# Weight units asked for earlier and the last two down tiles of a block taken together in an eight-core encoder trunk

## The diff under test

The spin matmuls are dropped, the first six tiles are normed, turned and copied in another order and on other engines, and the first weight units are asked for at other points. From z part 20 on two weight units are asked for in each step, where one was asked for from part 21; in up stage a the steps with two are 10 to 13, not 12 to 19. In both down stages (of the last layer only the first) the last two tiles run together, unit by unit, and the norms that follow them are moved into the next stage.

```diff
-UP_TWO = (12, 13, 14, 15, 16, 17, 18, 19)
+UP_TWO = (10, 11, 12, 13)
...
+            def down_two(us, ks):
+
+                l = us[0][0]
+                blk, src, base = ("a", act_a, 0) if us[0][2] < 8 else ("b", act_b, HB)
+                for u, k in zip(us, ks):
+                    pairs_of[u] = k
+                    own(2 * k, D_POST, u)
+                    own(2 * k + 1, D_POST, u)
+                for ui in range(NPAIR // 2):
+                    q = unit_no(l, "d" + blk, ui)
+                    pe.wait_ge(W_IN[W_SLOT[q]], q)
+                    w = wslot[W_SLOT[q]]
+                    for u, k in zip(us, ks):
+                        a, p = tile_col(u[2])
+                        for kt in (2 * ui, 2 * ui + 1):
+                            pe.wait_ge(P_GATE, (l, blk, kt))
+                            for hf in range(2):
+                                c0 = kt % 2 * D + hf * 512
+                                m = pe.i.matmul(bank(2 * k + hf, 0, 512), src[kt].ap(a - base, a - base + p),
+                                                w.ap(c0, c0 + 512), start=kt == 0, stop=kt == NPAIR - 1)
+                        if ui == NPAIR // 2 - 1:
+                            m.then_inc(O_MM.h, O_MM.up(u))
+                            release[q] = (O_MM, u)
+                        elif u == us[1]:
+                            m.then_inc(D_UNIT.h, D_UNIT.up(q))
+                            release[q] = (D_UNIT, q)
...
-            pe.wait_ge(D_INIT, "spin")
             for t in range(3):
-                spin(WARM[t])
                 turn(("i", 0, t), t + 1)
-            spin(WARM[3])
+            turn(("i", 0, 3), 2)
...
-                    if l == 0 and 6 <= p < 10:
+                    if l == 0 and 4 <= p < 8:
                         weights(1)
-                    if p > 20:
-                        weights(1)
+                    if p >= 20:
+                        weights(2)
...
-                weights(1)
                 for i in range(NPAIR):
...
                 root((l, "d", DA_TILES[-2]), "post")
-                weights(4)
-                root((l, "d", DA_TILES[-2]), "pre")
-                weights(5)
                 root((l, "d", DA_TILES[-1]), "post")
-                weights(2)
-                root((l, "d", DA_TILES[-1]), "pre")
+                weights(1)
                 for i in range(NPAIR):
+                    if i == 2:
+                        root((l, "d", DA_TILES[-2]), "pre")
+                        root((l, "d", DA_TILES[-1]), "pre")
+                    weights(1)
                     gate(l, "b", i)
-                    weights(1)
```

More of the change, by code:

```diff
@@ L151 @@
 TURNED = 8
-WARM = (24, 4, 5, 14)
 NU = 78
@@ L202, in late_squares @@
         return [("i", 0, t) for t in INIT_STEPS.get(p, ())]
-    return [(l - 1, "d", 15)] if p == 5 else []
+    return [(l - 1, "d", DB_TILES[p - 6])] if p in (4, 5) else []
 def late_norms(l, p):
@@ L223, in norm_order @@
         us += [(l, "o", t) for t in range(NT)]
-        us += [(l, "d", t) for t in DA_TILES + DB_TILES[:-1]]
-    return us + [(L - 1, "d", DB_TILES[-1])]
+        us += [(l, "d", t) for t in DA_TILES + DB_TILES[:-2]]
+    return us + [(L - 1, "d", t) for t in DB_TILES[-2:]]
 NORMS = norm_order()
@@ L485, in copied @@
         def copied(u):
-            return (A_HT, u) if u[2] in (1, 2, 4, 5) else (D_HT, u)
+            return (A_HT, u) if u[2] in (1, 3, 5) else (D_HT, u)
         def turned(u):
@@ L567, in turn @@
                 m.then_inc(T_MM.h, T_MM.up(u))
-            def spin(n):
-                for _ in range(n):
-                    pe.i.matmul(bank(0, 0, 368), ones128.ap(0, 128), sqp[1].ap(0, 368), start=True, stop=True)
             def z_product(l, p, m):
@@ L731, in run_pe @@
                     if l == 0 and p == 0:
-                        turn(("i", 0, 3), 2)
                         turn(("i", 0, 4), 3)
                     z_product(l, p, 2)
+                    if l == 0 and p == 0:
+                        turn(("i", 0, 5), 2)
                     if p >= 2:
@@ L739, in run_pe @@
                         pool_mix(l, p - 1)
-                    if l == 0 and p == 0:
-                        turn(("i", 0, 5), 2)
                     for u in out_tile(l, p):
@@ L753, in run_pe @@
                         turn_of += 1
-                for t in DA_TILES:
-                    down_product((l, "d", t), UP_PAIRS[turn_of % 4], t == DA_TILES[-1])
+                for t in DA_TILES[:-2]:
+                    down_product((l, "d", t), UP_PAIRS[turn_of % 4], False)
                     turn_of += 1
+                down_two([(l, "d", t) for t in DA_TILES[-2:]], [UP_PAIRS[(turn_of + k) % 4] for k in range(2)])
                 for i in range(NPAIR):
@@ L759, in run_pe @@
                     up_product_b(l, i, 1)
[L760 to L764, removed]
+                for t, k in zip(DB_TILES[:-2], DB_PAIRS):
+                    down_product((l, "d", t), k, False)
+                if l + 1 < L:
+                    down_two([(l, "d", t) for t in DB_TILES[-2:]], DB_PAIRS[-2:])
+                else:
+                    down_product((l, "d", DB_TILES[-2]), DB_PAIRS[-2], False)
+                    last_product(LAST, DB_PAIRS[-1])
         ua_pair = {}
@@ L936, in run_act @@
             act.i.activation(out=b_cst[:, 195:196], in_=epsv.ap(0, 1), func=AF.Square)
-            for t in range(FIRST - 2):
+            for t in range(4):
                 squares_pre(("i", 0, t))
             turned_copy(("i", 0, 1), 2)
-            turned_copy(("i", 0, 2), 3)
             squares_pre(("i", 0, 4))
+            squares_pre(("i", 0, 5))
+            turned_copy(("i", 0, 3), 2)
             for l in range(L):
@@ L950, in run_act @@
                     if l == 0 and p == 0:
-                        squares_pre(("i", 0, 5))
-                        turned_copy(("i", 0, 4), 3)
                         turned_copy(("i", 0, 5), 2)
@@ L988, in run_act @@
                         sample_in((l, "o", 16))
-                for t in DA_TILES[:-1]:
+                for t in DA_TILES[:-2]:
                     squares_post((l, "d", t))
                     squares_pre((l, "d", t))
+                squares_post((l, "d", DA_TILES[-2]))
                 squares_post((l, "d", DA_TILES[-1]))
                 for i in range(NPAIR):
[L994 to L997, removed]
+                    for t_ in range(2):
+                        up_taps_b(l, i, t_)
+                        if i == 1:
+                            squares_pre((l, "d", DA_TILES[t_ - 2]))
                     silu(l, "b", i)
-                for t in DB_TILES[:-1]:
+                for t in DB_TILES[:-2]:
                     squares_post((l, "d", t))
                     squares_pre((l, "d", t))
+                squares_post((l, "d", DB_TILES[-2]))
+                if l == L - 1:
+                    squares_pre((l, "d", DB_TILES[-2]))
                 squares_post((l, "d", DB_TILES[-1]))
@@ L1168, in run_dve @@
             dve.i.memset(ones128.ap(0, 128), 1.0 / 128)
-            dve.i.memset(sqp[1].ap(0, 368), 0.0).then_inc(D_INIT.h, D_INIT.up("spin"))
             dve.i.memset(ident.ap(0, 128), 1.0).then_inc(D_INIT.h, D_INIT.up("id"))
@@ L1185, in run_dve @@
             pre_norm(("i", 0, 0))
+            turned_copy(("i", 0, 0), 1)
             pre_norm(("i", 0, 1))
             pre_norm(("i", 0, 2))
-            turned_copy(("i", 0, 0), 1)
             pre_norm(("i", 0, 3))
+            turned_copy(("i", 0, 2), 3)
             pre_norm(("i", 0, 4))
-            turned_copy(("i", 0, 3), 2)
             pre_norm(("i", 0, 5))
+            turned_copy(("i", 0, 4), 3)
             v3 = b_vec[:, :].rearrange("p (l c) -> p l c", l=L)
@@ L1202, in run_dve @@
                 for p in range(NPART):
+                    if p == 22:
+                        head_norm(l, p - 3, 1)
+                        head_norm(l, p - 3, 0)
                     if p:
@@ L1206, in run_dve @@
                         pooling(l, p - 1)
-                    if p >= 3:
+                    if p >= 3 and p != 22:
                         head_norm(l, p - 3, 1)
@@ L1213, in run_dve @@
                     gated_u(l, p)
-                    if l and p == 1:
-                        residual((l - 1, "d", DB_TILES[-1]))
+                    if l and p in (1, 2):
+                        residual((l - 1, "d", DB_TILES[p - 3]))
                     if p:
@@ L1253, in run_dve @@
                     pre_norm((l, "d", t))
+                post_gain((l, "d", DA_TILES[-2]))
                 post_gain((l, "d", DA_TILES[-1]))
-                residual((l, "d", DA_TILES[-1]))
                 for i in range(NPAIR):
[L1257 to L1261, removed]
+                    for t_ in range(2):
+                        up_older_taps_b(l, i, t_)
+                        if i == 0:
+                            residual((l, "d", DA_TILES[t_ - 2]))
+                        if i == 2:
```

(55 more changed lines are left out.)

## The computation

```python
h = rmsnorm(x, g_pre_mix)
z = h @ w_in                                   # 1024 -> 2048: [v | B | C | u]
ya = einsum(pooled(v) - v, pool_mix) * pool_scale     # trailing means over 2, 4, 8, 16 rows
yb = B * causal_dwconv(C * u, conv_w)
mix = concat(head_rmsnorm(ya), head_rmsnorm(yb)) @ w_out
x = x + rmsnorm(mix, g_post_mix)
h = rmsnorm(x, g_pre_ffn)
g, v = split(causal_dwconv(h @ w_up, ffn_conv_w))     # 1024 -> 2 * 2816
x = x + rmsnorm((silu(g) * v) @ w_down, g_post_ffn)
```

## Where the time went without the edit

| quantity | before |
|---|---|
| median of three runs | 2709.69 us (2678.3 to 2795.88) |
| profiled execution | 2685.83 us, span 2684.0 us, core 2 |
| spans of the other seven cores | 2665.7 to 2668.8 us |
| TensorE busy | 2638.0 us, 98% |
| VectorE, ScalarE, GpSimd busy | 69%, 49%, 45% |
| mean granted clock | 0.995 on core 2, 0.997 to 0.998 on the others |

### Its profile

One profiled execution on the slowest core, in us unless ns is written; L12 is line 12 of the kernel. 1 busy time (PEld: TensorE's weight loads), 2 busy tenths in 40 slices (PEclk: granted clock), 3 DMA queues, 4 the chain that ended last, 5 costly groups with the idle time before them and its releaser, 6 DMA issues.

```text
span 2684.0 us, 44875 instructions; the slowest of 8 cores (2665.7 to 2684.0 us)
## 1 busy us (share of the span) xinstructions
PE 2638.0 (98%) x14419; PEld 1409.5 (53%) x14591; DVE 1856.2 (69%) x1991; ACT 1327.3 (49%) x2240; POOL 1214.9 (45%) x1773
## 2 busy tenths in 40 slices
PE   8999999999999989999999999999999999999998
PEld 5554445664655434566465544456546554445653
DVE  6988755774688856577468887457747888746764
ACT  5775433552567533355256754245426665424542
POOL 5874433442666433344266644234426754424431
PEclk9999999999999999999999999999999999999999
DMA  8779867744836996764483678486456476938432
GB/s 209 165 145 176 169 121 157 130 72 123 166 99 130 126 160 134 149 132 71 115 181 96 141 159 168 109 178 96 71 138 143 118 169 139 171 90 173 72 71 88
DMA packets 221366, 356.98 MB, mean 133 GB/s; under 512 B 141584, under 2 KB 142736, under 8 KB 221136
## 3 DMA queue, kind: packets, MB, share of 16 engines
q0 software_dynamic: 45504, 164.12, 37.6%
q1 hardware_dynamic: 175488, 189.71, 28.4%
q10 hardware_dynamic: 144, 0.26, 0.0%
HBM read 415.79 MB, written 69.84 MB: 181 GB/s over the span
## 4 chain that ended last, share of the span: by engine, by line
PE 89%; SPq 4%; DVE 2%; DMA 2%; issue 1%; POOL 1%; ACT 1%; DVEq 0%; POOLq 0%; ACTq 0%
PE psum_all L713 24%; PE psum_all L657 22%; PE psum_all L692 18%; PE psum_all L583 14%; PE psum_all L629 7%; SPq L1549 2%; DMA sb_sm<-sb_hs 1%; SPq L1530 1%; PE psum_all L653 1%; PE psum_all L604 0%; PE psum_all L606 0%; PE psum_all L596 0%; DVE sb_hs L1020 0%; PE psum_all L678 0%; DVE sb_r L1089 0%
## 5 line engine op out<-in xcount | busy, mean ns | idle before, releaser
L1410 POOL TENSOR_TENSOR sb_r<-sb_r 128x1024 bf16<-128x1024 f32 (+1 forms) x176 | 426.6, 2424 | 694.4 <-DVE sb_r L1165 389.0
L713 PE MATMUL psum_all<-sb_h,sb_w 128*128 128x366 bf16 x4224 | 656.5, 317 | 0.0
L692 PE MATMUL psum_all<-sb_h,sb_w 128*128 128x512 bf16 x2760 | 614.6, 381 | 15.9 <-DVE sb_r L1154 9.0
L657 PE MATMUL psum_all<-sb_w,sb_r 128*128 128x512 bf16 x2713 | 595.8, 379 | 3.5 <-issue 0.6
L713 PEld LDWEIGHTS psum_all<-sb_h,sb_w 128*128 128x128 bf16 x4224 | 408.6, 97 | 247.8
L583 PE MATMUL psum_all<-sb_h,sb_w 128*128 128x364 bf16 (+3 forms) x3072 | 489.2, 313 | 3.0 <-ACT sb_h L835 1.3
L692 PEld LDWEIGHTS psum_all<-sb_h,sb_w 128*128 128x128 bf16 x2816 | 275.7, 98 | 348.9 <-issue 22.9
L657 PEld LDWEIGHTS psum_all<-sb_w,sb_r 128*128 128x128 bf16 x2772 | 270.8, 98 | 327.4 <-issue 1.6
L583 PEld LDWEIGHTS psum_all<-sb_h,sb_w 128*128 128x128 bf16 x3072 | 298.9, 98 | 170.9 <-issue 8.5
L1161 DVE SCALAR_TENSOR_TENSOR sb_r<-psum_all,sb_vec,sb_r 128x1092 f32<-128x1092 f32 (+2 forms) x224 | 244.4, 1109 | 146.6 <-ACT sb_r L925 146.6
L1299 POOL TENSOR_TENSOR sb_ss<-sb_ss,sb_cst 128x1 f32<-128x1 f32 (+1 forms) x287 | 65.3, 228 | 570.8 <-ACT sb_tp L795 294.0
(11 more groups left out here) (99 smaller groups left out, 2274.3 us busy)
## 6 DMA issues: line engine op xcount, KB each, us to landing
sb_w<-wts POOLq DMA_DIRECT2D x312, 512.0 KB, 9.8
res<-sb_x SPq DMA_DIRECT2D x112, 512.0 KB, 4.2
sb_x<-res SPq DMA_DIRECT2D x112, 512.0 KB, 5.2
sb_x<-xp SPq DMA_DIRECT2D x32, 512.0 KB, 8.8
sb_g<-gains SPq DMA_DIRECT2D x16, 512.0 KB, 9.4
yp<-sb_x SPq DMA_DIRECT2D x15, 512.0 KB, 3.3
sb_h<-sb_hs SPq DMA_TRANSPOSE x120, 3.2
res<-sb_x SPq DMA_DIRECT2D x7, 256.0 KB, 5.0
```

The lines of the kernel that those rows point to most:

```text
L657: m = pe.i.matmul(bank(2 * k + hf, 0, 512, p), src[kt].ap(a - base, a - base + p), w.ap(c0, c0 + 512), start=kt == 0, stop=kt == NPAIR - 1)
L692: m = pe.i.matmul(bank(ua_pair[l, i, t_] * 2 + c, 0, 512), w.ap(c0, c0 + 128), hv[kt].ap(512 * c, 512 * c + 512), start=kt == 0, stop=kt = ...
L713: m = pe.i.matmul(bank(k, 0, CB + 2), w.ap(c0, c0 + 128), hv[kt].ap(a - 2, a + CB), start=kt == 0, stop=kt == KT - 1)
L1410: pool.i.tensor_tensor(dst, b_r[:, g:g + n], b_r[:, v:v + n], ALU.mult).then_inc(P_GATE.h, P_GATE.up((l, blk, i)))
```

## On the chip

Change in run time: +2.0%.

The change made the kernel slower: a median of 2755.78 us (2722.04 to 3154.37) beside 2723.49 us for the kernel before in the same comparison, a ratio of 1.0203 with a 95% interval of 1.0151 to 1.0255. So the change lost time, while whether it lost more or less than 2% stays open. The profiled execution of the kernel after took 2722.04 us, the fastest of its six, against 2685.83 us.

The account below looks back on a forecast made before the run. The prediction took TensorE to bound the kernel. From the profiled 2685.8 us, -1 for the start, -8 for the stall of core 2 and +3 for new waits gave about 2680 us, with a range of 2663 to 2708 us.

Parts of the forecast that it names:

- What bounds the kernel: TensorE bounds the whole kernel, busy 2638.0 of 2684.0 us on the slowest core; only its idle 46 us can be won.
- The start: Start of the kernel: dropping the spins may bring the first product 2 us forward, with clock and weight risks; -1 us.
- The stall of one core: Up stage a, core 2: eight units ahead recover half of its 16 us against the other cores, -8 us.
- New waits behind the paired down tiles: Behind the last two down tiles, run together: two tiles' norms following at once delay banks and taps, +3 us.
- The strongest other way: Up stage a: early requests collide with transposes and out-tile traffic; three further stalls of 12 us, 2716 us; chance 0.04.

## Afterwards

### Why the prediction was wrong

The forecast was no change (2680 us, 0.92 for within 2%), and a small gain in its sum (from 2685.8 us); the kernel took 2755.78 us in the median and was 1.0203 times as slow as before (1.0151 to 1.0255). The main cause, stated outright: asking for four more weight units ahead of up stage a sends the DMA engines into a backlog, SyncE's queue falls behind, the sample tile's transpose comes late, and ScalarE stands at step 15 of the stage waiting for it, which stops TensorE for 11 to 30 us at a time. With those eight early requests alone in the kernel before, the ratio was 1.0282 (1.0163 to 1.04); with only the requests put back in the kernel after, it was 1.0028 (0.9973 to 1.0084).

- **What bounds the kernel: right, with the idle time misread.** TensorE bounds it, and what was lost is almost all waiting: core 7, the slowest after, waited 45.8 us in up stage a, where core 2, the slowest before, had waited 12.4 us, and its span is 36.2 us longer. A little clock comes with it: in the 10 us behind one such wait the granted clock was 0.81. The prediction put about 20 of the 46 idle us before at the start; the rows give 9.9 us in the first 40 us, because the spin products count as busy there.
- **The start, counted as -1 us: right in direction, a little small.** The first product did not come 2 us sooner: without the spin matmuls the first 16 z products began later on the slowest core (21.43 us, not 19.67), after 2.02 us of waiting for a weight unit, and took 4.85 us, not 2.55. The prediction named both risks, the clock and the weights; the rows give a granted clock of 1.00 over those microseconds, so what slowed the products is not shown. But behind them TensorE ran with no more gaps, and the first pooling product came at 34.42 us where it had come at 35.92. Over all cores it came at 32.29 to 34.42 us, where it had come at 34.48 to 37.60, a gain of 2.6 us in the mean.
- **The stall of one core, counted as -8 us: wrong, and this is the step that failed.** The prediction saw core 2 lose 12.35 us of busy time in 70 us with the DMA engines at a share of 1.10, and took it for thin supply of weights, which eight units ahead would cure. In that same stretch only 3.4 us were waits for weights; 9.0 us were waits on VectorE, behind ScalarE, behind the sample tile's transpose, as the waits of core 2 between 946 and 1016 us say:

```profile
ACT sb_h L839 <- DMA sb_sm<-sb_hs: 18.0, 1, 18.0
PE psum_all L692 <- DVE sb_r L1154: 9.0, 2, 4.9
...
PE psum_all L692 <- DMA sb_w<-wts: 3.4, 2, 1.9
```

The weights were in the main the load that made the transpose late, not the thing that was missing. More units ahead added to that load: SyncE issued transposes in over 5 us in 28 of 32 stretches (eight cores, four layers) of the kernel after, against 8 of 32 before, and TensorE had a long wait for it in 11 of 32 up stages, against 1.
- **New waits behind the paired down tiles, counted as +3 us: near in size by luck, and not the cause.** The slowest core has 4.1 us of short waits in the z parts (six, the longest 1.3 us). Only three of them, 0.7 us in all, lie behind the paired tiles, and the kernel before had about as much there. The other three, 1.0 to 1.3 us each, lie near the last parts, where VectorE now does a head norm ahead of the gating that TensorE waits for; that this is the reason is read from the order of its instructions and was not tested alone. With the requests put back and all of this left in, no difference could be measured.
- **The strongest other way: right in direction, half right in the mechanism, too small in price and in chance.** It was given as the eight requests from part 20 on, and those at step 10, colliding with transposes and tile traffic, three further stalls of 12 us, 2716 us, with 0.04 for over 2%. The requests at the end of the z parts do it; moving the steps with two requests to 10 to 17 alone gave 1.0026 (0.9975 to 1.0077). The stalls are up to 32 us each (with six units), and each of the four layers can have one: with the early requests alone the slowest core had four, 72.3 us in sum.
- **What matters is that the extra units come ahead of the last out tiles.** With four more in steps 0 to 3 of the up stage, behind the z parts, two executions took 2748.95 and 2755.42 us; with six units in place of four at the end of the z parts the ratio was 1.0169 (1.0089 to 1.0249). Two units more from step 10 on, behind the last out product, cost nothing that shows (the 1.0026 above).
- **Without ScalarE's early stop the loss nearly goes.** With ScalarE taking in the sample tile after step 21, not 15, and the requests still early, the ratio was 1.0044 (0.9996 to 1.0092): the DMA engines were still at a share of 1.14, but TensorE was busy for 70.00 of 70 us in the stretch in which core 2 of the kernel before had been busy for 57.28. The backlog then costs elsewhere: the slowest core waited 28.0 us for weights in down stages a.

Two rows that should have warned were in the trace before. In up stage a seven cores ran without a long wait while the DMA engines were already at a share around 1.0 for much of it (on core 4 1.00 over 210 to 300 us and 0.93 over 946 to 1016 us, though 0.63 over 900 to 960 us). Such a stretch has little room for a burst, whatever the average of the span says, which was 133 GB/s and a share of about 66% for the two big queues. And what a burst does stood there too: at the end of down stage a eleven units are asked for within 11 us, and the next transpose's issue took 17 to 24 us, on every core and in each of the first three layers. TensorE had no wait for that one (busy 30.00 of the 30 us from 450 us on, on core 4), so it cost nothing. On core 4 of the kernel before, GpSimd and then SyncE:

```profile
436.27 2.29 POOL L1283 DMA_DIRECT2D sb_w<-wts  x4
...
440.32 2.85 POOL L1283 DMA_DIRECT2D sb_w<-wts  x5
...
445.79 1.13 POOL L1283 DMA_DIRECT2D sb_w<-wts  x2
```

```profile
453.58 23.60 SPq L1549 DMA_TRANSPOSE sb_h<-sb_hs  x1
```

One thing stays open: why the backlog, once there, goes on when no more weights are asked for than before. In matching stretches of 90 us with eleven weight requests each, tile traffic held the DMA engines 2.2 times as long per MB after the change as before, and 1.9 times as long per packet, while the packets of the weight queue took no longer. The Trainium skill, "DMA: Bandwidth & Descriptors", section "Queues, rings and completion order", says that a DMA engine takes turns between the queue rows it has work for, a packet at a time. Longer packet times of the tile traffic with more weight packets waiting would fit that, but no run here separates it from contention in memory or on chip.

### What to carry to other kernels

Before asking for transfers earlier, look at the DMA share of the very stage that they will fall into, and at who else's transfers wait there: if the engines are full and the weights arrive in time as it is, deeper prefetch only delays the others. Follow a wait in the list back through every engine to its first cause before taking it for the one that the change cures; here it read "VectorE", and was a transpose by DMA. An engine in the middle of the critical loop should take in data that isn't needed until the next stage as late as it can: one constant, step 21 for step 15, brought a loss of 2% down to 0.4% (1.0203 to 1.0044, the latter within 0.9996 to 1.0092). In the kernel before it was not tried.

### What was not expected of the hardware

- The time to issue a transfer from SyncE is not fixed: a transpose's issue took 1.24 us with the DMA engines keeping up and 4.03 to 20.25 us in the backlog (core 4 of the kernel after), and a store's up to 17.77 us, not about 0.6. The queue that orders transposes, stores and loads thus becomes a bottleneck itself.
- A burst has effects long after it. In the kernel after core 4 was still issuing transposes in 20.25 us at 329.65 us, some 145 us after the slow issues began, though the requests per step had long been those of the kernel before.
- A queue can be far behind and cost nothing. With the eight early requests alone in the kernel before, three cores kept 2667.1 to 2668.2 us although their transposes, too, were issued in up to 20.13, 18.80 and 17.58 us; on another core the sample tile came too late in all four layers, and it took 2756.2 us. The time of the slowest core rose by 72 us over that of the kernel before, the mean of the eight by 24 us.
